# Down projection by seven block products in a stage of its own, behind the gate and up rounds

## The chip, the core and the metric

The kernel runs on one core of a Trainium2 chip. The metric is the device time of one launch in microseconds (us), median of the runs; lower is better. All data are float32. Where a matrix product is needed, each operand is cut into a rounded part ("hi", ScalarE) and the rest ("lo", VectorE), and three matmuls hi·hi, lo·hi and hi·lo stand for one.

## What is computed

The reference is one inference step of a decoder layer for 2048 prompt tokens and 64 sample tokens, width 1024. The change is in its last third, the feed-forward part with 2816 inner columns:

```python
h2 = rms_norm(x, norm_ffn_w)
g, u = jnp.split(h2 @ w_ffn_in, 2, axis=-1)
...
gc = conv_b + gp[:, 0:T] * conv_w[0] + gp[:, 1:T + 1] * conv_w[1] + gp[:, 2:T + 2] * conv_w[2]
x = x + (jax.nn.silu(gc) * u) @ w_down
```

`gp` is `g` with two earlier rows in front; the convolution runs along the tokens.

## The kernel before

There are three blocks: attention, a recurrent memory (mLSTM), and `late`, which holds the output projection and the feed-forward part. `late` writes one hand-made instruction order for each engine, with semaphores between them; nothing is scheduled by a planner. Each engine runs its own list strictly in order, and SyncE (SP) issues nearly all transfers in order too: an instruction or a DMA that waits holds up all that is behind it on its engine.

The tokens are in three groups (`GROUPS`): group 0 has 512 prompt and 64 sample tokens, groups 1 and 2 have 768 prompt tokens each. The 2816 inner columns are taken 256 at a time, so a group has 11 rounds (`NP`), 33 in all. A round has a gate unit (u = 0) and an up unit (u = 1). Each unit is a 2 by 2 block product done with seven block products instead of eight (`PRODUCTS`, a Strassen–Winograd form): block sums of the activations are made once (`A_SUMS`), those of the weights in each round by GpSimd (`sums_b`, four TENSOR_TENSOR of 128x512, lines 3177 to 3183). A product is 4 chunks times 3 matmuls with half the group's tokens as the moving side (384 columns, 288 in group 0). "P0" to "P6" are the seven products of a unit.

Around the unit (lines of the profile):

- `round_b` (ScalarE, L2794) and `split_b` (VectorE, L2969) cut the four pieces of the weights into hi and lo.
- `keep_first` (ScalarE, L2826) and five `combine` (VectorE, L2997) take the products out of PSUM into `gp` (gate) and, later in the round, into the same buffer for up. P3 may start only after combine 0, P5 after combine 1, P6 after combine 2, since they reuse the bank.
- `conv_head` (ScalarE), `tap` (VectorE, L3009, two instructions for each x) and `silu_of` (ScalarE) make the convolved gate in `t`; `gate` (GpSimd, L3191, two instructions) multiplies it by up, `heads` and `tails` copy a few columns.
- `project_down` (TensorE, L114 to L116) runs the down projection of the round before, between the two units: for every token tile and each of two halves of 512 output columns (12 items in a large group, 10 in group 0), 2 chunks times 3 matmuls of 512 columns. `add` (VectorE, L3023) adds each item from PSUM to `acc`, which holds the whole output of the group.
- At a change of group, `load_next_a` loads seven blocks of activations of the next group (786 KB each); `turn_over`, and down items kept back for this (`ahead`), lie beside it.

The weights of the next gate unit are loaded after P6 of the gate unit (`load_gate`), into the same buffer.

## Time and profile before

| | |
|---|---|
| three runs, median (lowest, highest) | 2337.79 us (2336.33, 2346.86) |
| span of the profiled execution | 2333.3 us |
| median of the runs less that span | 4.5 us |
| granted TensorE clock over the span | 0.995 |
| TensorE busy | 98% |
| VectorE, ScalarE, GpSimd busy | 66%, 36%, 40% |
| DMA traffic | 247 MB, mean 106 GB/s |

The span runs from the first to the last instruction of the profiled execution. The feed-forward part takes it from about 890 us to the end. A busy TensorE is not the same as TensorE at its peak: matmuls overlap, and the distance between two starts tells their true price.

### The profile page before, as it was taken

How to read it: one execution, taken by the hardware profiler on the slowest of the kernel's cores; microseconds unless marked ns; L12 is line 12 of the kernel's file. 1: busy time of each engine (PE TensorE's matmuls, PEld its weight loads, DVE VectorE, ACT ScalarE, POOL GpSimd, SP SyncE). 2: the span in 40 equal slices, each digit the busy share in tenths (PEclk: the TensorE clock that was granted, in tenths of full speed). 3: DMA queues.
4: the chain of work that ended last, by engine and by line, in shares of the span. 5: the costliest groups of instructions: out<-in, count | busy, mean ns of one | idle time of the engine just before them, and what ended most of it. 6: DMA issues, size and time to landing. Idle time of an engine off the chain costs nothing.

```text
span 2333.3 us, 34616 instructions
## 1 busy us (share of the span) xinstructions
PE 2278.3 (98%) x13687; PEld 2017.3 (86%) x13687; DVE 1543.1 (66%) x2404; ACT 851.5 (36%) x1457; POOL 928.2 (40%) x724
## 2 busy tenths in 40 slices
PE   7999999999999998999999999999999999999999
PEld 6889878888777887888888899999999999999997
DVE  5666655665673546777777867666768776667665
ACT  4555622222232334333344433233334333333331
POOL 4333312222120437464544554345436343444351
PEclk9999989999999999999999999999999999999999
DMA  7433222221154555222222622221224422221221
GB/s 278 161 128 110 93 61 103 82 82 61 39 197 135 189 180 193 82 91 91 73 91 95 242 72 73 72 66 61 73 73 167 163 72 73 73 71 56 73 73 73
DMA packets 152955, 247.43 MB, mean 106 GB/s; under 512 B 18523, under 2 KB 114551, under 8 KB 150727
## 3 DMA queue, kind: packets, MB, share of 16 engines
q1 hardware_dynamic: 152763, 245.16, 30.9%
q8 instruction: 109, 1.79, 0.3%
q14 instruction: 51, 0.42, 0.1%
q0 software_dynamic: 32, 0.07, 0.0%
HBM read 189.28 MB, written 56.87 MB: 105 GB/s over the span
## 4 chain that ended last, share of the span: by engine, by line
PE 74%; DVE 4%; POOL 3%; DMA 2%; issue 2%; ACT 0%; SPq 0%; POOLq 0%; DVEq 0%; ACTq 0%
PE bank L114 13%; PE bank L115 12%; PE bank L116 12%; PE bank L2685 11%; PE bank L2686 11%; PE bank L2687 11%; DMA late_b_raw<-in_w_ffn_in_dram 2%; DVE late_t L3009 1%; DVE late_acc L3023 1%; POOL late_t_raw L3177 1%; DVE late_act_lo L2979 1%; PE bank L1626 1%; PE bank L1630 1%; PE bank L2628 1%; PE bank L2637 1%
## 5 line engine op out<-in xcount | busy, mean ns | idle before, releaser
L2997 DVE TENSOR_TENSOR late_gp<-bank,late_gp 128x384 f32<-128x384 f32 (+1 forms) x330 | 172.2, 522 | 327.4 <-PE bank L2687 327.2
L2685 PE MATMUL bank<-late_a_hi,late_b_hi 128*128 128x384 f32 (+1 forms) x1056 | 342.5, 324 | 1.8 <-ACT late_gp L2826 1.2
L2686 PE MATMUL bank<-late_a_lo,late_b_hi 128*128 128x384 f32 (+1 forms) x1056 | 341.2, 323 | 0.0
L2687 PE MATMUL bank<-late_a_hi,late_b_lo 128*128 128x384 f32 (+1 forms) x1056 | 340.1, 322 | 0.0
L3191 POOL TENSOR_TENSOR late_t<-late_t,late_gp 128x768 f32<-128x768 f32 (+1 forms) x66 | 132.2, 2021 | 509.3 <-DVE late_gp L2997 509.3
L114 PE MATMUL bank<-late_d_hi,late_act_hi 128*128 128x512 f32 (+1 forms) x724 | 283.5, 392 | 8.7 <-DVE late_acc L3023 5.2
L115 PE MATMUL bank<-late_d_lo,late_act_hi 128*128 128x512 f32 (+1 forms) x724 | 282.1, 390 | 0.0
L116 PE MATMUL bank<-late_d_hi,late_act_lo 128*128 128x512 f32 (+1 forms) x724 | 282.0, 390 | 0.0
L2685 PE MATMUL bank<-late_a_hi,late_t_hi 128*128 128x384 f32 (+1 forms) x792 | 259.6, 328 | 14.1 <-DVE late_gp L2997 14.0
L3023 DVE TENSOR_TENSOR late_acc<-bank,late_acc 128x512 f32<-128x512 f32 (+1 forms) x374 | 242.5, 679 | 34.5 <-PE bank L116 34.0
L2686 PE MATMUL bank<-late_a_lo,late_t_hi 128*128 128x384 f32 (+1 forms) x792 | 256.2, 324 | 0.0
L2687 PE MATMUL bank<-late_a_hi,late_t_lo 128*128 128x384 f32 (+1 forms) x792 | 255.4, 323 | 0.0
L2826 ACT ACTIVATE late_gp<-bank 128x384 f32<-128x384 f32 (+1 forms) x132 | 61.2, 464 | 491.1 <-PE bank L2687 490.5
L2685 PEld LDWEIGHTS bank<-late_a_hi,late_b_hi 128*128 128x128 f32 x1056 | 198.1, 188 | 4.6 <-issue 2.4
L2686 PEld LDWEIGHTS bank<-late_a_lo,late_b_hi 128*128 128x128 f32 x1056 | 198.3, 188 | 1.6
L2687 PEld LDWEIGHTS bank<-late_a_hi,late_b_lo 128*128 128x128 f32 x1056 | 198.4, 188 | 0.0
L3177 POOL TENSOR_TENSOR late_t_raw<-late_b_raw 128x512 f32<-128x512 f32 x66 | 102.4, 1552 | 181.1 <-DMA late_b_raw<-in_w_ffn_in_dram 181.0
L2969 DVE TENSOR_TENSOR late_b_lo<-late_b_raw,late_b_hi 128x1024 fp32r<-128x1024 f32 x132 | 164.8, 1249 | 11.7 <-POOL late_t_raw L3183 11.7
L114 PEld LDWEIGHTS bank<-late_d_hi,late_act_hi 128*128 128x128 f32 (+1 forms) x724 | 133.5, 184 | 42.5 <-DVE late_acc L3023 9.9
L2685 PEld LDWEIGHTS bank<-late_a_hi,late_t_hi 128*128 128x128 f32 x792 | 149.0, 188 | 21.5 <-issue 15.3
L114 PE MATMUL bank<-att_next_hi,att_next_hh 128*128 128x512 f32 (+1 forms) x384 | 158.8, 413 | 2.1 <-DVE ml_vx L1941 2.1
L116 PEld LDWEIGHTS bank<-late_d_hi,late_act_lo 128*128 128x128 f32 (+1 forms) x724 | 133.6, 184 | 31.1
(358 smaller groups left out, 5032.2 us busy)
## 6 DMA issues: line engine op xcount, KB each, us to landing
late_b_raw<-in_w_ffn_in_dram SPq DMA_DIRECT2D x66, 1024.0 KB, 5.1
late_d_raw<-in_w_down_dram SPq DMA_DIRECT2D x32, 1024.0 KB, 4.9
att_next_hh<-h_parts SPq DMA_DIRECT2D x16, 1024.0 KB, 4.8
late_a_raw<-h_parts SPq DMA_DIRECT2D x14, 768.0 KB, 6.0
att_x<-in_x_prompt_dram SPq DMA_DIRECT2D x16, 512.0 KB, 5.1
h_parts<-att_h_hi SPq DMA_DIRECT2D x16, 512.0 KB, 3.1
h_parts<-att_h_lo SPq DMA_DIRECT2D x16, 512.0 KB, 4.6
late_x<-in_x_prompt_dram SPq DMA_DIRECT2D x16, 512.0 KB, 3.6
```

The costliest lines, as they stand in the source:

```text
L114: nc.tensor.matmul(out, a_hi, b_hi, start=first, stop=False)
L115: nc.tensor.matmul(out, a_hi, b_lo, start=False, stop=False)
L116: return nc.tensor.matmul(out, a_lo, b_hi, start=False, stop=last)
L2685: nc.tensor.matmul(out, w_h, hi[:, c, :], start=first, stop=False, skip_group_check=True)
L2686: nc.tensor.matmul(out, w_h, lo[:, c, :], start=False, stop=False, skip_group_check=True)
L2687: ins_ = nc.tensor.matmul(out, w_l, hi[:, c, :], start=False, stop=last, skip_group_check=True)
L2826: nc.scalar.activation(dst, bank[0][:, 0:G.H], ACT.Copy).then_inc(c_act, 1)
L2969: nc.vector.tensor_tensor(lo, raw, hi.bitcast(F32), ALU.subtract).then_inc(b_split, 1)
L2997: nc.vector.tensor_tensor(dst, bk, src, ALU.add).then_inc(c_dve, 1)
L3023: nc.vector.tensor_tensor(sl, bank[8 - RING + N % RING][0:rows, :], sl, ALU.add).then_inc(added, 1)
L3177: nc.gpsimd.tensor_tensor(tt(T3), b(1, 1), b(0, 1), ALU.subtract).then_inc(b_summed, 1)
L3191: nc.gpsimd.tensor_tensor(t[:, x, 0:G.TG], t[:, x, 0:G.TG], whole(G, x), ALU.mult).then_inc(act_made, 1)
```

## The change

The down projection leaves the rounds. The kernel gets two stages.

Stage one is the 33 rounds with the gate and up units only. The up unit has PSUM banks of its own (3 to 5) and a buffer of its own (`up`), `t` is double, and the raw weights go through a buffer of their own (`c_raw`), so that the gate weights of the next round are loaded once the gate unit's last piece of this round is split. In each round VectorE makes four sums of blocks of the activations (`sum_act`), and SP stores seven blocks (three parts and four sums) to the DRAM tensor `act_parts`. `store_act` stands ahead of the load of the next up weights on SP. The sample tokens keep a small down projection in the rounds (`sample_down`, 12 matmuls), which group 0 alone needs.

Stage two is the down projection of all 2048 prompt tokens as a 2 by 2 block product (two halves of the tokens by two of the output columns, summed over two halves of the inner columns) in seven products. Each product is 11 turns; a turn loads one block of activations (512 KB) and one block of `w_down` (256 KB, more where a sum is needed), cuts them into hi and lo and runs 8 token tiles times 3 matmuls of 512 columns, one PSUM bank for each tile. After 11 turns the eight banks are added to the output (`add_y`, `keep_u`, `sum_x`).

```diff
-            for i in range(NP):
-                r = (G, i)
-                unit(r, 0)
-                if i == NP - 1:
-                    project_down(before(r), range(G.ahead))
-                elif before(r) is not None:
-                    project_down(before(r), range(before(r)[0].NI))
-                unit(r, 1)
-            project_down((G, NP - 2), range(G.ahead, G.NI))
...
+                unit(r, 0)
+                if G.index == 1 and i == 0:
+                    turn_conv_s()
+                    pe.wait_ge(rows_kept, 2)
+                unit(r, 1)
+                p = before(r)
+                if p is not None and p[0].sample:
+                    sample_down(p)
...
+        def down_turn(n):
+            m, i = divmod(n, NP)
+            s = n % RINGS
+            pe.wait_ge(y_split, 2 * n + 2)
+            for j in range(HJ):
...
+                a = slice(j * P, (j + 1) * P)
+                ins_ = mm3(nc, bank[j][:, :], y_hi[s][:, a], y_lo[s][:, a], e_hi[s][:, :], e_lo[s][:, :], i == 0, i == NP - 1)
...
+        for n in range(NDOWN):
+            down_turn(n)
```

VectorE, in a round (`p` is the round before, `nxt` the next; `late_a` is the last round of a group):

```diff
+            combine(r, 0, 4)
+            sum_act(p, 0)
+            sum_act(p, 1)
+            tap(r, 0)
+            combine(r, 1, 0)
+            sum_act(p, 2)
+            sum_act(p, 3)
+            tap(r, 1)
+            if p is not None and p[0].sample:
+                split_d(p, 1)
+            combine(r, 1, 1)
+            split_b(nxt, 0, 0)
+            if late_a:
+                split_a(nxt[0], 0)
...
+            combine(r, 1, 2)
```

GpSimd, and SP:

```diff
         def sums_b(r, u):
-            pool.wait_ge(b_in[u], 16 * (r[0].index * NP + r[1] + 1))
+            w_prod(pool, before(r), 7 * u + 6)
+            pool.wait_ge(b_in[u], 16 * (turn(r) + 1))
...
+        def load_b(u, r):
+            if turn(r) >= 1:
+                w_split(sp, before(r), 4 * u + 3)
...
+                    load_b(0, after(r))
...
+                    store_act(before(r))
+                    load_b(1, after(r))
...
+            w_made(sp, r, 1)
+            sp.dma_start(a_dram[0:2, i, :, cols].rearrange("m p n -> p m n"), t_of(r)[:, :, 0:G.PH]).then_inc(landed, 16)
+            sp.dma_start(a_dram[2, i, :, cols], act_part(r, 1, 1)).then_inc(landed, 16)
+            w_sums(sp, r, 3)
+            sp.dma_start(a_dram[3:7, i, :, cols].rearrange("m p n -> p m n"),
+                         s_act[:, 0:4 * G.PH].rearrange("p (m n) -> p m n", m=4)).then_inc(landed, 16)
```

What VectorE has in a round of group 1, from the last gate combine (in before) or the last two (in the change) on. Before:

```order
L2997 TENSOR_TENSOR late_gp<-bank,late_gp 128x384
L3009 SCALAR_TENSOR_TENSOR late_t<-late_gp,late_cc,late_t 128x768 x2
L3023 TENSOR_TENSOR late_acc<-bank,late_acc 128x512
L3009 SCALAR_TENSOR_TENSOR late_t<-late_gp,late_cc,late_t 128x768 x2
L3023 TENSOR_TENSOR late_acc<-bank,late_acc 128x512 x3
L2969 TENSOR_TENSOR late_t_lo<-late_t_raw,late_t_hi_7668 128x512
```

In the change:

```order
L3173 TENSOR_TENSOR late_gp<-bank,late_gp 128x384 x2
L3155 TENSOR_TENSOR late_s_act<-late_t_7679 128x384
L3155 TENSOR_TENSOR late_s_act<-late_s_act,late_t_7679 128x384
L3185 SCALAR_TENSOR_TENSOR late_t_7680<-late_gp,late_cc,late_t_7680 128x768 x2
L3173 TENSOR_TENSOR late_up<-bank,late_up 128x384
L3155 TENSOR_TENSOR late_s_act<-late_t_7679 128x384
L3155 TENSOR_TENSOR late_s_act<-late_t_7679,late_s_act 128x384
L3185 SCALAR_TENSOR_TENSOR late_t_7680<-late_gp,late_cc,late_t_7680 128x768 x2
```

The first `late_up<-bank` row is combine 0 of the up unit; ahead of it now stand two sums and two taps, where the whole down projection of a round stood between gate and up before.

What GpSimd has in a round of group 1 (7679 and 7680 are the two buffers of `t`, 7675 and 7676 those of `c_raw` for gate and up). Before:

```order
L3191 TENSOR_TENSOR late_t<-late_t,late_gp 128x768 x2
L3196 COPY late_cc<-conv_cols 128x40
L3200 COPY late_gp<-halo 128x2x2
L3177 TENSOR_TENSOR late_t_raw<-late_b_raw 128x512
L3179 TENSOR_TENSOR late_b_raw<-late_b_raw 128x4x128
L3181 TENSOR_TENSOR late_t_raw<-late_b_raw 128x512
L3183 TENSOR_TENSOR late_t_raw<-late_b_raw,late_t_raw 128x512
L3215 COPY halo<-late_gp 128x4
```

In the change:

```order
L3371 TENSOR_TENSOR late_t_raw<-late_c_raw_7676,late_t_raw 128x512
L3379 TENSOR_TENSOR late_t_7680<-late_t_7680,late_up 128x768 x2
L3384 COPY late_cc<-conv_cols 128x40
L3388 COPY late_gp<-halo 128x2x2
L3403 COPY halo<-late_gp 128x4
L3365 TENSOR_TENSOR late_t_raw<-late_c_raw_7675 128x512
L3367 TENSOR_TENSOR late_c_raw_7675<-late_c_raw_7675 128x4x128
L3369 TENSOR_TENSOR late_t_raw<-late_c_raw_7675 128x512
L3371 TENSOR_TENSOR late_t_raw<-late_c_raw_7675,late_t_raw 128x512
```

The sums of the up weights moved ahead of the gates; those of the next gate weights (7675) follow the tails directly, and wait for P6 of the gate unit instead of for a transfer issued after P6.

VectorE in the last round of group 1, in the change, from combine 1 of the up unit on:

```order
L3173 TENSOR_TENSOR late_up<-bank,late_up 128x384
L3130 TENSOR_TENSOR late_b_lo<-late_c_raw_7675,late_b_hi_7665 128x8x128
L3121 TENSOR_TENSOR late_a_lo<-late_a_raw,late_a_hi 128x1536
L3173 TENSOR_TENSOR late_up<-bank,late_up 128x384
L3130 TENSOR_TENSOR late_t_lo<-late_t_raw,late_t_hi_7667 128x512
L3121 TENSOR_TENSOR late_a_lo<-late_a_raw,late_a_hi 128x1536
```

Here the split of a newly loaded activation block stands ahead of combine 2; before, the first such split stood behind combine 3.

## Rows read from the trace of the kernel before

**Rows 1.** Page: span, and busy time of TensorE.

```profile
span 2333.3 us, 34616 instructions
PE 2278.3 (98%) x13687; PEld 2017.3 (86%) x13687; DVE 1543.1 (66%) x2404; ACT 851.5 (36%) x1457; POOL 928.2 (40%) x724
```

**Rows 2.** Page: the chain that ended last, shares of the span by engine.

```profile
PE 74%; DVE 4%; POOL 3%; DMA 2%; issue 2%; ACT 0%; SPq 0%; POOLq 0%; DVEq 0%; ACTq 0%
```

**Rows 3.** Waits of TensorE, 890 to 2328 us: total, times, longest.

```profile
PE bank L2685 <- DVE late_gp L2997: 14.4, 16, 2.7
PE bank L114 <- DVE late_acc L3023: 5.2, 10, 1.0
PE bank L114 <- DVE late_d_lo L2974: 3.5, 2, 2.7
PE bank L2685 <- ACT late_gp L2826: 1.2, 1, 1.2
```

**Rows 4.** Timeline of TensorE: start us, duration; where its kind of work changes.

```profile
1130.27 0.29 PE L2685 MATMUL bank<-late_a_hi,late_b_hi 128*128 128x288 f32 x1
...
1153.49 0.40 PE L114 MATMUL bank<-late_d_hi,late_act_hi 128*128 128x512 f32 x1
...
1167.98 0.29 PE L2685 MATMUL bank<-late_a_hi,late_b_hi 128*128 128x288 f32 x1
...
1556.93 0.34 PE L2685 MATMUL bank<-late_a_hi,late_b_hi 128*128 128x384 f32 x1
...
1586.58 0.39 PE L114 MATMUL bank<-late_d_hi,late_act_hi 128*128 128x512 f32 x1
...
1602.90 0.34 PE L2685 MATMUL bank<-late_a_hi,late_b_hi 128*128 128x384 f32 x1
```

**Rows 5.** Timeline of VectorE in one round of group 1.

```profile
1585.12 1.22 DVE L2969 TENSOR_TENSOR late_b_lo<-late_b_raw,late_b_hi 128x1024 fp32r<-128x1024 f32 x1
1586.78 0.56 DVE L2997 TENSOR_TENSOR late_gp<-bank,late_gp 128x384 f32<-128x384 f32 x1 [0.44 <-PE bank L2687]
1587.25 2.06 DVE L3009 SCALAR_TENSOR_TENSOR late_t<-late_gp,late_cc,late_t 128x768 f32<-128x768 f32 x2
...
1593.61 1.50 DVE L2969 TENSOR_TENSOR late_t_lo<-late_t_raw,late_t_hi 128x512 fp32r<-128x512 f32 x1
1595.03 1.27 DVE L3023 TENSOR_TENSOR late_acc<-bank,late_acc 128x512 f32<-128x512 f32 x2
1596.22 1.21 DVE L2969 TENSOR_TENSOR late_t_lo<-late_t_raw,late_t_hi 128x1024 fp32r<-128x1024 f32 x1
```

**Rows 6.** Timeline of GpSimd in the same round.

```profile
1570.35 4.16 POOL L3191 TENSOR_TENSOR late_t<-late_t,late_gp 128x768 f32<-128x768 f32 x2 [17.81 <-DVE late_gp L2997]
...
1593.27 1.28 POOL L3179 TENSOR_TENSOR late_b_raw<-late_b_raw 128x512 f32<-128x512 f32 x1
1594.63 1.63 POOL L3181 TENSOR_TENSOR late_t_raw<-late_b_raw 128x512 f32<-128x512 f32 x1
1596.34 2.25 POOL L3183 TENSOR_TENSOR late_t_raw<-late_b_raw,late_t_raw 128x512 f32<-128x512 f32 x1
```

**Rows 7.** Timeline, group 0: a combine of VectorE, and the matmul that waits for it.

```profile
1146.48 0.45 DVE L2997 TENSOR_TENSOR late_gp<-bank,late_gp 128x288 f32<-128x288 f32 x1
...
1147.08 0.38 PE L2685 MATMUL bank<-late_a_hi,late_t_hi 128*128 128x288 f32 x1 [0.71 <-DVE late_gp L2997]
```

**Rows 8.** Page: DMA issues, KB each, median us to landing.

```profile
late_b_raw<-in_w_ffn_in_dram SPq DMA_DIRECT2D x66, 1024.0 KB, 5.1
...
late_x<-in_x_prompt_dram SPq DMA_DIRECT2D x16, 512.0 KB, 3.6
```

**Rows 9.** Windows: the change from group 1 to 2, two slices of its loads.

```profile
1770.40:1836.35 65.95, 63.66 (x313) 56.19 (x313) 60.26 (x64) 30.92 (x33) 30.48 (x17) 1.00 0.53 183
...
1786.00:1790.00 4.00, 4.00 (x25) 4.00 (x24) 2.69 (x5) 3.69 (x3) 0.00 (x0) 1.00 1.01 331
1794.00:1798.00 4.00, 3.98 (x18) 2.98 (x17) 4.00 (x6) 0.84 (x1) 3.23 (x1) 1.00 0.98 335
```

**Rows 10.** Groups by line: split and rounding of an activation block.

```profile
L2961 DVE TENSOR_TENSOR late_a_lo<-late_a_raw,late_a_hi 128x1536 fp32r<-128x1536 f32 x14 | 28.2, 2023 | 0.0
...
L2784 ACT ACTIVATE late_a_hi<-late_a_raw 128x1536 fp32r<-128x1536 f32 x14 | 20.7, 1484 | 7.0 <-DMA late_a_raw<-h_parts 6.9
```

**Rows 11.** Timeline: the last matmul.

```profile
2327.72 0.40 PE L116 MATMUL bank<-late_b_hi,late_act_lo 128*128 128x512 f32 x1
```

More of the change, by code:

```diff
@@ L2615, in _ @@
-        for j in range(groups[-1].ntile):
-            store_y(groups[-1], j)
+                if G.index == 1 and i == 0:
+                    store_conv_s()
+                    load_acc_s()
+                if G.index == 1 and i == 2:
+                    store_y_s()
+                if i == NP - 1 and r != LAST:
+                    H = groups[G.index + 1]
+                    if G.index == 0:
+                        w_h_out(sp, final)
+                        w_s_out(sp, final.pair)
+                        x1_out.wait(sp, final)
+                        x1_out.wait(sp, final - 1)
+                    load_next_a(H)
@@ L2832, in conv_head @@
             w_cdve(act, r, 3 + x)
-            w_aspl(act, before(r), x)
-            nc.scalar.activation(t[:, x, 0:G.TG], whole(G, x), ACT.Identity, scale=cc[:, x, CC - 2:CC - 1],
+            if x == 0 and turn(r) > 1:
+                w_act_out(act, before(r, 2))
+                if before(r, 2)[0].sample:
+                    w_aspl(act, before(r, 2), 0)
+            nc.scalar.activation(t_of(r)[:, x, 0:G.TG], whole(G, x), ACT.Identity, scale=cc[:, x, CC - 2:CC - 1],
                                  bias=cc[:, x, CC - 1:CC]).then_inc(t_made, 1)
@@ new lines, in step @@
+            keep_first(r, 1, 0)
+            round_b(nxt, 0, 0)
+            silu_of(r, 0)
+            if p is not None and p[0].sample:
+                round_d(p, 1)
+            keep_first(r, 1, 1)
+            if late_a:
+                round_a(nxt[0], 0)
+            silu_of(r, 1)
+            if nxt is None:
+                for n in range(RINGS):
+                    round_turn(n)
+            round_b(nxt, 0, 1)
+            if late_a:
+                round_a(nxt[0], 1)
+            round_b(nxt, 0, 2)
@@ L3073, in step @@
-            for s in range(5):
-                combine(r, 1, s)
-                if s < 4:
-                    split_b(nxt, 0, s)
-                if i == NP - 1 and nxt is not None and s >= 3:
-                    split_a(nxt[0], (A11, S2)[s - 3])
-        def turn_over(G):
-            H = groups[G.index + 1]
-            for n in range(G.ahead, G.NI):
-                add((G, NP - 2), n)
-                if n == G.ahead + 1:
-                    split_a(H, A12)
-                if n == G.ahead + 3:
-                    split_a(H, S3)
+                split_acts(p)
@@ L3124, in _ @@
                 step((G, i))
-            if G is not groups[-1]:
-                turn_over(G)
-        G = groups[-1]
-        for x in range(2):
-            split_d(LAST, x)
-        for q in range(3):
-            for n in range(max(G.ahead, 4 * q), 4 * q + 4):
-                add(before(LAST), n)
-            for x in range(2):
-                split_act(LAST, x, q)
-        for n in range(G.NI):
-            add(LAST, n)
+        split_turn(2)
+        split_turn(3)
+        for n in range(4):
+            sum_act(LAST, n)
+        for n in range(RINGS, NDOWN):
+            m, i = divmod(n, NP)
+            split_turn(n)
+            if i == 1 and m:
+                for j in range(HJ):
+                    add_y(m - 1, j)
+        for j in range(HJ):
+            add_y(6, j)
     @block.gpsimd
```

694 lines of the change are left out of this document (416 added, 278 removed).

## Prediction, written before the changed kernel ran

> **What bounds the kernel now.** I read the page first: TensorE is busy 98% of a span of 2333.3 us [rows 1], and the chain that ended last runs on it for 74% of the span, with no other engine above 4% [rows 2]. So only two things can change the time: how much TensorE has to do, and how long it stands. The waits of TensorE over the feed-forward part, 890 to 2328 us, come to 24.3 us in all, of which 14.4 are for VectorE's combines [rows 3]. The timeline gives the true price of a matmul, from the distance between starts: the 72 of 512 columns in a large round take 16.32 us, 0.2267 each; the 168 of 384 columns take 29.65 us, so a product of twelve takes 2.12. In group 0 a round is 23.22 us of units, with one wait of 0.71 in them [rows 4, 7], so 22.5 without it and 1.61 a product, and then 14.49 of down projection. A large round is 45.97 us, a round of group 0 37.71.
>
> **What the change removes.** The prompt's down projection was 11 rounds times 32 (8, 12 and 12) items times 6 = 2112 matmuls. It becomes 77 turns times 24 = 1848. The sample's 132 stay. 264 fewer at 0.2267 are 59.8 us. Of the 24.3 us of waits [rows 3] about 20 are tied to the old order (the wait of 0.71 in each round of group 0, waits for `add`, and those at the changes of group); the rest belongs to the first round, where the first up weights come late, and stays. That is 80 us to be gained if TensorE never stands in the new order.
>
> **What it takes away from TensorE's neighbours.** A large round shrinks to 29.65 us, one of group 0 to 22.5 + 12 x 0.2267 = 25.2. The down projection, 16.32 us between the gate and up units, was what VectorE and GpSimd worked under. The sums of work alone still fit. In a large round VectorE has ten combines (0.48 each, by the starts at 1586.78 and 1587.25), 8.1 us of weight splits, 4.1 us of taps [rows 5] and about 2 us of new sums: 19 of 29.65. GpSimd has eight sums at 1.36 and 4.16 us of gates [rows 6], 16 with its copies.
>
> The two do not work side by side, though. At 1593.27 GpSimd begins a sum of 1.28 us. VectorE's split of 512 columns begins at 1593.61 and takes 1.50: it ends 0.56 after GpSimd's end. GpSimd's next begins at 1594.63, takes 1.63 and ends 1.2 after that split; its fourth sum, begun 0.12 after a VectorE split of 1.21, takes 2.25 instead of 1.28 [rows 5, 6]. Instructions of VectorE with two inputs in SBUF and those of GpSimd go one after the other, and each time the one that waits is next. The two adds of 1595.03, whose one input is in PSUM, take 1.27 together beside a GpSimd sum and are not slowed. The Trainium skill says the same (SBUF — State Buffer, "Who interferes with whom"): the shared port pair is an exclusive lock, and the second one fully blocks. It does not say who goes next where both have work queued; the rows do. If a collision only shared bandwidth, the stalls below would be near nothing and the first rival would be the forecast.
>
> **A large round, walked through.** P6 of the gate unit ends at a time I call 0. Combine 4 runs from 0.2 to 0.7. GpSimd's sums for the next gate weights were held back before by a transfer issued only now; in the change the weights are there and P6 is what they wait for, so they start at 0.25. VectorE's list ahead of combine 0 of the up unit is two sums of 384 columns (0.42 each, by 0.56 for 512), then two taps (0.87 each; 2.06 the pair with its start). All have two SBUF inputs. The turns: GpSimd to 1.53, sum to 1.95, GpSimd to 3.15, sum to 3.6, GpSimd to 4.8, tap to 5.65, GpSimd to 6.85, tap to 7.7. Combine 0 starts at 7.7, and the matmul behind it starts 0.6 after a combine's start [rows 7], 0.7 for the wider one: 8.4. P3 of the up unit could have started at 3 x 2.12 = 6.35. **TensorE stands 2.05 us.** In the gate unit the gates of the round before (2.08 each) lie across splits 1 and 2 of the up weights, and combine 2 behind them comes 0 to 0.8 us late by who wins the first turn; with up weights that land late (SP stores the four sums first, after the fourth sum at about +10) I take 0.65. Together 2.7 us for each of 20 ordinary large rounds, 54 us.
>
> **A round of group 0** has shorter products but the same weight work, plus the two splits of `w_down` (1.1 us each) and the copies of the sample columns. The split of `w_down` stands ahead of combine 4, and each tap has a small sample tap behind it that takes a turn too. The same walk: GpSimd's first sum starts 1.85 after P6, combine 0 at 8.75, the matmul at 9.35 against 3 x 1.61 = 4.8: 4.5 us. Combine 1 of the up unit stands behind two more sums, four taps and the second split of `w_down`: 1.0 us. Combine 2 of the gate unit: 0.9. Together 6.4 us in each of 10 rounds, 64 us.
>
> **The two changes of group.** Before, down items lay beside the loads; the stretch from 1770.40 to 1836.35 has 2.3 us in which TensorE is not busy [rows 9]. Now the activation loads stand on SP behind the stores and the up weights, about 10 us after P6. Ahead of the end of the first block are 0.8 MB of stores, 1 MB of weights and 0.8 MB of the block; at 331 GB/s, which is what the queue gives when full [rows 9], that is 8 us, then rounding 1.48 and a split of 1.7 to 2.0 [rows 10]. But VectorE has that split ahead of combine 2 of the up unit, so P6 starts at about +22 instead of +15: 7 to 8 us. The other blocks come 2.4 us apart, with rounding and split each in line, and cost 3 to 4 more in the next gate unit. 11 us each, 22 us.
>
> **The second stage.** A turn is 24 x 0.2267 = 5.44 us, 77 of them 419 us. For each turn VectorE has 1.1 + 0.6 us, ScalarE 1.6, GpSimd at most two sums and two additions of 1.3: all fit. The ring of four leaves 16.3 us from a freed slot to its use; 512 KB lands in 3.6 [rows 8], rounding and splits take 3, so there is room. The tight place is the third product (m = 2): 1.31 MB a turn, 16 more loads and stores of 262 KB in its 60 us, 18.6 MB in all: 310 GB/s of the 331 seen. There the split that stands ahead of the adds comes 11 to 12 us after its slot is freed, where TensorE wants the bank at 10.9. I take 8 us for the stage, between 2 (only the adds at six changes of product) and 25 (that product at 220 GB/s takes 85 us instead of 60; a single weight load, 1 MB in 5.1 us [rows 8], makes 205 GB/s). The Trainium skill (DMA: Bandwidth & Descriptors, "Bandwidth") has 1 MB in 6.15 us; here it lands in 5.1, and by the page's figure the up weights would be a microsecond later in each round, some 10 to 20 us on the whole, which is an estimate from that page and not in the sum. The tail behind the last matmul (2327.72 of 2333.3 [rows 11]) is again one add and a store: no change.
>
> **The sum.** -59.8 - 20 + 54 + 64 + 22 + 8 = +68 us: a span of 2401.5. The three runs' median lies 4.5 us above the profiled span, so 2406 us.
>
> **The rivals.**
> - *The collisions cost little: faster.* If VectorE is ahead by one turn, or the weights come so late that the sums miss the taps as they do now (GpSimd starts them at 1591.9, when the taps are over [rows 5, 6]), 80 us of gain meets some 10 us in group 0, 8 at the changes of group and 4 in the second stage: -58, 2280 us. For it speaks that all sums of work fit (19 of 29.65). Against it: nothing in the new order delays those sums. The balance tips at 80 us of stalls, 2.4 us for each of the 33 rounds, if nothing stands elsewhere.
> - *Half of it.* The walk is right in group 0, but in large rounds a VectorE instruction gets in ahead of GpSimd's first sum and another two while GpSimd waits on its own semaphore (0.08 between its sums): 1 us instead of 2.7, 34 us less: 2372 us, the lower edge of my own case.
> - *A loop through SP: much slower.* The up weights of the next round stand behind the store that waits for the fourth sum. If they land 2 to 3 us after the round's end, GpSimd and ScalarE start late, and everything behind in order: 20 x 2.5 on top, 2456 us.
> - *No gain, no loss:* stalls of 70 to 90 us in all, as a mixture of the first two.
>
> **How the numbers follow.** A measurement of this kernel tells about 0.5% (12 us) from no change. The forecast, slower by 1.5 to 4% (2370 to 2440), gets 0.60 together with its half case; much slower 0.12; no change 0.08; faster 0.20, since 30 us of error in one walk times 22 or 10 rounds is easy to make, though the walk's largest term (four GpSimd sums ahead of combine 0) is plain. The range from 2282 to 2445 leaves out the far part of the slow rival and the best part of the fast one; the likeliest case alone is 2370 to 2440.
>
> **What the profile would show.** A first stage of rounds of 32.3 us (large) and 31.6 (group 0), against 29.65 and 25.2 if I am wrong; TensorE waiting for VectorE's combine into `late_up`, once a round for 2 us and 4.5 in group 0; GpSimd's four sums at 1.9 to 2.2 us instead of 1.28 just behind P6; two gaps of 7 us at the changes of group, before P6 of an up unit; a second stage of 420 to 430 us with 5.44 us a turn and a mean of 0.2267 a matmul, its waits in the third product. The prediction fails if rounds stay under 30.5 us, or if the second stage is bound by transfers.

## Result and the profile after

The changed kernel takes 2395.73 us (median of 4 runs, 2391.7 to 2397.84), the one before 2338.13: a ratio of 1.0246, 95% interval 1.0229 to 1.0263. The profiled execution has a span of 2396.1 us against 2333.3, 62.8 more. The page of the profile, against [rows 1, 2]:

```profile
span 2396.1 us, 34477 instructions
PE 2255.7 (94%) x13423; PEld 1994.9 (83%) x13423; DVE 1651.3 (69%) x2271; ACT 901.9 (38%) x1524; POOL 1025.2 (43%) x811
...
PE 56%; DVE 11%; issue 9%; POOL 7%; DMA 2%; ACT 1%; SPq 0%; DVEq 0%; POOLq 0%; ACTq 0%
```

The 264 matmuls are gone. TensorE's share of the chain fell from 74% to 56%, and what took its place is VectorE and GpSimd. The waits of TensorE from 880 us to the end, against [rows 3]:

```profile
PE bank L2803 <- DVE late_up L3173: 89.5, 37, 8.0
PE bank L2803 <- DVE late_gp L3173: 18.8, 28, 5.7
...
```

109 us instead of 24, nearly all for a combine of VectorE, and five sixths of it in the up unit. Where they stand is in the timeline of TensorE. Apart from the start (9.6 us before 940 us) and a few waits of 0.6 us, there is one wait in each large round, one in each round of group 0, and two at each change of group. These rows are one of group 0, then large rounds and the change from group 1 to 2:

```profile
1221.48 0.37 PE L2803 MATMUL bank<-late_a_hi,late_t_hi 128*128 128x288 f32 x1 [3.52 <-DVE late_up L3173]
...
1527.43 0.41 PE L2803 MATMUL bank<-late_a_hi,late_t_hi 128*128 128x384 f32 x1 [1.66 <-DVE late_up L3173]
...
1559.23 0.41 PE L2803 MATMUL bank<-late_a_hi,late_t_hi 128*128 128x384 f32 x1 [1.66 <-DVE late_up L3173]
...
1591.03 0.41 PE L2803 MATMUL bank<-late_a_hi,late_t_hi 128*128 128x384 f32 x1 [1.66 <-DVE late_up L3173]
1605.52 0.66 PE L2803 MATMUL bank<-late_a_hi,late_b_hi 128*128 128x384 f32 x1 [8.01 <-DVE late_up L3173]
1621.49 0.66 PE L2803 MATMUL bank<-late_a_hi,late_t_hi 128*128 128x384 f32 x1 [5.74 <-DVE late_gp L3173]
...
1640.56 0.41 PE L2803 MATMUL bank<-late_a_hi,late_t_hi 128*128 128x384 f32 x1 [1.65 <-DVE late_up L3173]
```

The wait before 1527.43 is that of P3 of the up unit. From it to the same wait at 1559.23 is one large round, 31.80 us. The two timelines around it, VectorE first, answer to [rows 5, 6]:

```profile
1519.57 0.56 DVE L3173 TENSOR_TENSOR late_gp<-bank,late_gp 128x384 f32<-128x384 f32 x1 [0.94 <-PE bank L2805]
1520.04 1.28 DVE L3155 TENSOR_TENSOR late_s_act<-late_t 128x384 f32<-128x384 f32 x1
1521.43 1.47 DVE L3155 TENSOR_TENSOR late_s_act<-late_s_act,late_t 128x384 f32<-128x384 f32 x1
1522.82 4.00 DVE L3185 SCALAR_TENSOR_TENSOR late_t<-late_gp,late_cc,late_t 128x768 f32<-128x768 f32 x2
1526.74 0.55 DVE L3173 TENSOR_TENSOR late_up<-bank,late_up 128x384 f32<-128x384 f32 x1
```

```profile
1519.62 1.30 POOL L3365 TENSOR_TENSOR late_t_raw<-late_c_raw 128x512 f32<-128x512 f32 x1 [0.73 <-PE bank L2805]
1520.99 1.49 POOL L3367 TENSOR_TENSOR late_c_raw<-late_c_raw 128x512 f32<-128x512 f32 x1
1522.56 1.49 POOL L3369 TENSOR_TENSOR late_t_raw<-late_c_raw 128x512 f32<-128x512 f32 x1
1524.12 1.88 POOL L3371 TENSOR_TENSOR late_t_raw<-late_c_raw,late_t_raw 128x512 f32<-128x512 f32 x1
```

GpSimd's four sums begin as soon as P6 is done. The two activation sums of VectorE take 1.28 and 1.47 us where the same instruction takes 0.55 alone, the pair of taps 4.00 instead of 2.06, and combine 0 stands behind them. The windows by stage, for the granted clock (third number from the right):

```profile
945.00:1215.00 270.00, 239.84 (x1600) 227.78 (x1600) 242.53 (x294) 121.72 (x169) 163.31 (x141) 0.94 0.42 140
...
1280.00:1590.00 310.00, 292.84 (x1641) 286.52 (x1639) 261.91 (x250) 120.70 (x154) 184.12 (x130) 1.00 0.34 109
1590.00:1650.00 60.00, 43.36 (x222) 42.22 (x223) 49.68 (x47) 26.49 (x30) 23.28 (x14) 0.89 0.52 181
...
1960.00:2396.00 436.00, 431.02 (x1883) 352.35 (x1882) 215.92 (x218) 135.55 (x171) 140.93 (x89) 1.00 0.58 200
```

In group 0 and at the changes of group the clock is below 1, while in the kernel before it was 1.00 from 945 us to the end. The second stage starts at 1965.74 and its last matmul at 2390.98: 425.6 us with its end, with one wait of 0.3 us and the DMA engines 58% busy.

### The profile page after: what moved, and what is told of

It reads as the page before. It is cut to its first block, busy times and chain, and to the rows that moved or that the text cites. A ratio compares the mean times of both kernels' runs of the same rounds, so it can differ in the third digit from the quotient of the medians.

```text
span 2396.1 us, 34477 instructions
## 1 busy us (share of the span) xinstructions
PE 2255.7 (94%) x13423; PEld 1994.9 (83%) x13423; DVE 1651.3 (69%) x2271; ACT 901.9 (38%) x1524; POOL 1025.2 (43%) x811
## 4 chain that ended last, share of the span: by engine, by line
PE 56%; DVE 11%; issue 9%; POOL 7%; DMA 2%; ACT 1%; SPq 0%; DVEq 0%; POOLq 0%; ACTq 0%
PE bank L114 12%; PE bank L115 12%; PE bank L116 12%; PE bank L2803 6%; PE bank L2805 5%; PE bank L2804 5%; DVE late_t L3185 3%; DVE late_s_act L3155 2%; POOL late_t_raw L3369 2%; POOL late_c_raw L3367 2%; DVE late_gp L3173 2%; DVE late_t_lo L3130 1%; POOL late_t_raw L3365 1%; POOL late_t_raw L3371 1%; DVE late_t L3188 1%
## 5 line engine op out<-in xcount | busy, mean ns | idle before, releaser
L114 PE MATMUL bank<-late_e_hi,late_y_a_hi 128*128 128x512 f32 x616 | 241.7, 392 | 0.3 <-DVE late_up L3173 0.3
L116 PE MATMUL bank<-late_e_hi,late_y_a_lo 128*128 128x512 f32 x616 | 241.9, 393 | 0.0
L115 PE MATMUL bank<-late_e_lo,late_y_a_hi 128*128 128x512 f32 x616 | 241.0, 391 | 0.0
L3130 DVE TENSOR_TENSOR late_t_lo<-late_t_raw,late_t_hi 128x512 fp32r<-128x512 f32 (+1 forms) x132 | 200.9, 1522 | 51.8 <-POOL late_t_raw L3371 49.6
L3201 DVE TENSOR_TENSOR late_y_a_lo<-late_y_a_raw,late_y_a_hi 128x1024 fp32r<-128x1024 f32 x77 | 114.0, 1480 | 153.6 <-ACT late_y_a_hi L2989 153.6
L3130 DVE TENSOR_TENSOR late_b_lo<-late_c_raw,late_b_hi 128x1024 fp32r<-128x1024 f32 x128 | 210.9, 1664 | 0.2 <-ACT late_b_hi L2930 0.2
L3185 DVE SCALAR_TENSOR_TENSOR late_t<-late_gp,late_cc,late_t 128x768 f32<-128x768 f32 (+1 forms) x132 | 176.5, 1337 | 2.3
L2930 ACT ACTIVATE late_b_hi<-late_c_raw 128x1024 fp32r<-128x1024 f32 x128 | 134.6, 1052 | 79.2 <-PE bank L2805 75.9
L114 PE MATMUL bank<-att_next_hi,att_next_hh 128*128 128x512 f32 (+1 forms) x384 | 159.9, 416 | 2.1 <-DVE ml_vx L1941 2.1
L115 PE MATMUL bank<-ahead_ml_w_lo,att_next_hh 128*128 128x512 f32 (+1 forms) x384 | 154.1, 401 | 0.0
L116 PE MATMUL bank<-att_next_hi,att_next_hh 128*128 128x512 f32 (+1 forms) x384 | 153.2, 399 | 0.0
```

Of the source, the lines that this page charges most:

```text
L114: nc.tensor.matmul(out, a_hi, b_hi, start=first, stop=False)
L115: nc.tensor.matmul(out, a_hi, b_lo, start=False, stop=False)
L116: return nc.tensor.matmul(out, a_lo, b_hi, start=False, stop=last)
L2930: nc.scalar.activation(hi, raw, ACT.Copy).then_inc(b_rounded, 1)
L3130: nc.vector.tensor_tensor(lo, raw, hi.bitcast(F32), ALU.subtract).then_inc(b_split, 1)
L3185: ins_ = nc.vector.scalar_tensor_tensor(tb, gp[:, x, HEAD - s:HEAD - s + G.pn], col, tb, ALU.mult, ALU.add)
```

## Experiments

Each time stands beside runs of the kernel before on the same chip; the ratio is to these, with its 95% interval. A combine is an add of one PSUM and one SBUF input on VectorE.

**1. Combine 0 of the up unit ahead of the activation sums.**

```diff
             combine(r, 0, 4)
-            sum_act(p, 0)
-            sum_act(p, 1)
             tap(r, 0)
             combine(r, 1, 0)
+            sum_act(p, 0)
+            sum_act(p, 1)
```

> The two first sums of blocks go behind combine 0 of the up unit on VectorE; nothing else is changed. Theory (turns at the shared port): in a large round combine 0 then stands behind two taps and two or three of GpSimd's four sums instead of all four, so it starts about 4.5 us after P6 and TensorE's wait of 1.64 us before P3 of the up unit is gone in 20 rounds: large rounds of about 30.1 us instead of 31.8. In group 0 the four small taps still take turns with all four GpSimd sums, so the wait there falls only from 3.5 to about 2.8 us. Sum 33 + 7: about 2356 us. Rival (the weights or stores come late through the queue of SyncE): the round is held elsewhere, and the wait only moves; 2390 to 2400 us.

2376.76 us, 1.0159 (1.0137 to 1.0181): 19 us less than the changed kernel, half of what I expected. The waits of a large round, 31.2 us instead of the 30.1 expected, are now these:

```profile
1506.31 0.42 PE L2803 MATMUL bank<-late_a_hi,late_b_hi 128*128 128x384 f32 x1 [0.42 <-DVE late_gp L3173]
1519.50 0.41 PE L2803 MATMUL bank<-late_a_hi,late_t_hi 128*128 128x384 f32 x1 [0.42 <-DVE late_up L3173]
```

The wait of 1.66 before P3 is gone; one of 0.42 came before P5, for combine 1, which is now behind all four sums and a tap. The price of the queue ahead of a combine is real. Only the next combine in line inherits part of it. GpSimd's first sum now waits for something else too, the load of its weights:

```profile
1524.45 2.33 POOL L3365 TENSOR_TENSOR late_t_raw<-late_c_raw 128x512 f32<-128x512 f32 x1 [8.90 <-DMA late_c_raw<-in_w_ffn_in_dram]
```

**2. GpSimd's sums held until combine 0 is done.**

```diff
             w_prod(pool, before(r), 7 * u + 6)
+            if u == 0:
+                w_cdve(pool, before(r), 5)
             pool.wait_ge(b_in[u], 16 * (turn(r) + 1))
```

> GpSimd's four sums for the next gate weights wait for combine 0 of the up unit too. Theory (turns): combine 0 now comes in time, the wait before P3 is gone (1.64 and 3.5 us), but the same four sums then lie across the two other sums of blocks and the second tap pair, and combine 1 comes 12 us after P6 instead of 10.6 less: a wait of about 2 us before P5 of the up unit takes its place in large rounds, 1 to 4 us in group 0. The time stays within 15 us of the changed kernel: 2385 to 2410 us. Rival (only the place of the collision ahead of combine 0 costs): all waits of late_up are gone, 33 + 35 us faster, about 2330 us.

2392.79 us, 1.0233 (1.0207 to 1.0259). In a large round combine 0 is in time; the taps now meet the sums, and combine 1 behind them is 0.9 us late (about 2 expected). In group 0 the wait grows from 3.5 to 4.5 us. VectorE, then GpSimd:

```profile
1528.48 4.01 DVE L3185 SCALAR_TENSOR_TENSOR late_t<-late_gp,late_cc,late_t 128x768 f32<-128x768 f32 x2
1532.41 0.55 DVE L3173 TENSOR_TENSOR late_up<-bank,late_up 128x384 f32<-128x384 f32 x1
```

```profile
1526.66 1.47 POOL L3367 TENSOR_TENSOR late_t_raw<-late_c_raw 128x512 f32<-128x512 f32 x1 [5.54 <-PE bank L2805]
1528.21 1.50 POOL L3369 TENSOR_TENSOR late_c_raw<-late_c_raw 128x512 f32<-128x512 f32 x1
1529.79 1.88 POOL L3371 TENSOR_TENSOR late_t_raw<-late_c_raw 128x512 f32<-128x512 f32 x1
1531.75 1.88 POOL L3373 TENSOR_TENSOR late_t_raw<-late_c_raw,late_t_raw 128x512 f32<-128x512 f32 x1
```

It takes both: the same taps cost 4 us wherever GpSimd's sums lie beside them, and TensorE waits for whatever combine is behind.

**3. The splits of the next A behind all combines of the last round.**

```diff
             split_b(nxt, 0, 0)
-            if late_a:
-                split_a(nxt[0], 0)
...
             split_b(nxt, 0, 3)
             if late_a:
-                split_a(nxt[0], 3)
+                for n in range(4):
+                    split_a(nxt[0], n)
```

> At a change of group the four splits of activation blocks go behind combine 4 of the up unit, instead of between the combines. Theory (the split that waits for a load holds combine 2): the wait of 7 to 8 us before P6 is gone, but the next group's first product still waits for the first block, which lands when it did; so of 7.1 + 3.5 and 8.0 + 5.7 us about 6 to 8 us are saved in all: 2388 us. Rival (order of the splits is the whole cause): the waits at both changes vanish, 20 us saved: 2375 us. Other rival (the loads are the whole cause): no change, 2395 us.

2390.84 us, 1.0219 (1.0199 to 1.024): 5 us less than the changed kernel, where 6 to 8 were expected. The two waits of the change from group 1 to 2 become one gap of 14.8 us between matmul starts (1593.01 to 1607.79) in place of gaps of 8.3 and 6.1. The late loads, and not only the order of the splits, make the wait.

**4. The places of ring slots 1 and 2 exchanged** (each turn of the second stage reads its operands from one of four slots).

```diff
-    at_y_a = (at_w, at_w + 8 * D, at_b_hi0, at_b0)
+    at_y_a = (at_w, at_b_hi0, at_w + 8 * D, at_b0)
```

(and likewise for the weights of the slots)

> Second stage: the places in SBUF of ring slots 1 and 2 (blocks of activations and of w_down, hi and lo) are exchanged. In the changed kernel turns 4k and 4k+1 take 5.44 us and turns 4k+2 and 4k+3 take 5.56 and 5.60, though no matmul waits. If the place of the operands sets this, turns 4k+1 and 4k+3 are the slow ones now, and the time is unchanged. If it is the place in the sequence, or what other engines do at that time, 4k+2 and 4k+3 stay slow.

2397.8 us (2 runs), 1.0248. In the changed kernel turns in slots 0 to 3 take 5.46, 5.44, 5.56 and 5.60 us with no wait in them; here 5.44, 5.57, 5.45 and 5.59. The slow turns went with the place of the operands. The starts of matmuls of one kind, eight to a turn, show the two paces in the changed kernel, 5.58 and 5.44 us for eight (each from the middle of one turn to the middle of the next):

```profile
2001.51 0.40 PE L114 MATMUL bank<-late_e_hi,late_y_a_hi 128*128 128x512 f32 x1
...
2007.09 0.40 PE L114 MATMUL bank<-late_e_hi,late_y_a_hi 128*128 128x512 f32 x1
...
2013.33 0.39 PE L114 MATMUL bank<-late_e_hi,late_y_a_hi 128*128 128x512 f32 x1
...
2018.77 0.39 PE L114 MATMUL bank<-late_e_hi,late_y_a_hi 128*128 128x512 f32 x1
```

Why a place should cost 2 to 3% stays open. Waits are excluded, since none is there. A difference in transfers is unlikely: the DMA engines are about as busy in the turns of every slot, 0.56 to 0.59 of the time.

**5. SP's queue: loads ahead of stores.**

```diff
-                    store_act(before(r))
                     load_b(1, after(r))
+                    if i < NP - 1 or r == LAST:
+                        store_act(before(r))
...
                     load_next_a(H)
+                    store_act(before(r))
```

> The changed kernel with one thing moved on SP's queue: the load of a unit's weights goes ahead of the four stores of the activations' sums, and at a change of group the loads of the next group's A piece go ahead of the stores too. Theory (at a change of group the 1 MB of A loads is late because it is issued behind the stores and shares the DMA engines with them and with the weights): a large round stays at 31.8 us, since its two waits come from the sums on the vector and GpSimd engines; the two waits at each change of group (7.1 and 3.5, 8.0 and 5.7 us) become 4 to 5 us shorter at each change, with some clock regained after them: 2385 us, between 2380 and 2391. Rival (the bytes at the change fill the DMA engines, whatever their order): no change within 2 us, 2396. Second rival (the late stores hold back the next round's sums, since these overwrite what is stored): the large round grows by over 0.3 us and the time is above 2402.

2381.99 us, 1.0193 (1.0176 to 1.021): as expected. Large rounds stay at 31.8. The start of the second stage comes 15.9 us earlier (1949.85). Some 11.5 of that come from the two changes of group. Another 1.9 are there before the first round (its first matmul starts at 886.66 instead of 888.51), and the rest lies in group 0.

**6. Combines and taps ahead of the sums**, with that SP queue.

```diff
             combine(r, 0, 3)
+            combine(r, 0, 4)
+            tap(r, 0)
+            combine(r, 1, 0)
+            tap(r, 1)
+            combine(r, 1, 1)
             if p is not None and p[0].sample:
                 split_d(p, 0)
                 split_acts(p)
-            combine(r, 0, 4)
             sum_act(p, 0)
             sum_act(p, 1)
-            tap(r, 0)
-            combine(r, 1, 0)
-            sum_act(p, 2)
-            sum_act(p, 3)
-            tap(r, 1)
...
-            combine(r, 1, 1)
+            combine(r, 1, 2)
             split_b(nxt, 0, 0)
...
-            combine(r, 1, 2)
...
+            sum_act(p, 2)
+            combine(r, 1, 3)
+            sum_act(p, 3)
```

> The order on SP of the run beside it, and on the vector engine the combines of the up unit and the taps placed ahead of the activation sums: combine 4 of the gate unit, tap 0, combine 0, tap 1, combine 1, then sums 0 and 1, combine 2, the first split of the next round with the first subtraction of A, sum 2, combine 3, sum 3. Theory (the wait is the queue of short sums in front of combines on the vector engine; nothing else is short by more than 0.5 us): the large round goes from 31.8 to 30.0 to 30.5 us, a group-0 round from 30.5 to 28 to 29, the changes of group cost some 6 us each: 2396 - 20 x 1.5 - 10 x 2 - 8 = 2338, between 2325 and 2350. Rival one (the wait only moves behind: with the sums later, the gate unit's combines of the next round or the weight splits are late in their place): large rounds stay above 31.2 and the time is above 2370. Rival two (the loop over SP, in which the weights of the next round are loaded only when the unit is done, takes over, as the wait of the GpSimd sums for the load in the first experiment hints): waits fall by half, 2350 to 2370.

2369.33 us, 1.0134 (1.0118 to 1.015): 31 us above the forecast of 2338. The large round is 30.37 us, as the theory has it: 1.43 less. The rest I had not foreseen. Group 0 gains nothing, since each round now waits 1.4 us for the splits that I had moved back, and the second stage begins with a wait of 6.8. Rival two has the time (2350 to 2370), but not the reason: these waits are for splits that stand late in VectorE's order, or for loads behind the stores at the end of stage one (see run 9).

**7. Those splits put back in group 0's rounds.**

```diff
+            if p is not None and p[0].sample:
+                split_d(p, 0)
+                split_acts(p)
             combine(r, 0, 4)
             tap(r, 0)
             combine(r, 1, 0)
             tap(r, 1)
+            if p is not None and p[0].sample:
+                split_d(p, 1)
             combine(r, 1, 1)
```

> The reordered kernel with one thing put back: the splits of the sample's down weights and of its activations stand again ahead of combine 4 of the gate unit, and the second half of the down weights' split behind tap 1, in group 0's rounds alone. Theory (in the reordered kernel the wait of 1.4 us for these splits in each group-0 round, and 5.9 us at the change of group 0, took what the combines gave): 11 waits, 18.8 us in all, go, but the combines of the up unit get 1.2 + 0.3 us of splits back in front of them in each round, of which half shows: 2369 - 18.8 + 6 = 2356, between 2348 and 2363; the large rounds stay at 30.4 us. Rival (in group 0 the vector engine itself is the bound, 305 us busy of 340, and it only trades one wait for another): the time stays above 2364.

2365.93 us, 1.0113 (1.0098 to 1.0129). The rival's time holds: the waits of 1.4 us are gone, and group-0 rounds still go from 30.5 to 30.7.

**8. And combine 0 ahead of the fifth split of A** at a change of group.

```diff
             if turned:
+                combine(r, 0, 0)
                 split_a(G, 4)
             if p is not None:
                 split_b(r, 1, 0)
-            combine(r, 0, 0)
+            if not turned:
+                combine(r, 0, 0)
```

> The kernel of the run beside it, and in the first round of groups 1 and 2 combine 0 of the gate unit stands ahead of the fifth split of A and the first split of the weights on the vector engine. Theory (after the reordering the wait of 5.5 us before P3 at a change of group is for a combine that stands behind splits, whose product was done 4 us earlier): the wait falls to 1 to 2 us at each of the two changes, and the clock at half speed after it with it: 5 to 10 us below the run beside it; with that one at 2356 this is 2348, and not below the kernel of before. Rival (the fifth split of A is then late for P4 in its place): within 3 us of the run beside it.

2361.68 us, 1.009 (1.0076 to 1.0104): 4 us less than run 7, under the 5 to 10 expected. The wait before P3 of the gate unit fell from 5.4 to 2.5 us at the first change of group and from 5.5 to 4.2 at the second, not to 1 to 2. The waits in group 0, 945 to 1220 us, of run 6 and then of run 8:

```profile
PE bank L2805 <- DVE late_up L3175: 17.9, 9, 2.3
PE bank L114 <- DVE late_d_lo L3136: 12.4, 9, 1.4
PE bank L2805 <- DVE late_gp L3175: 9.9, 9, 1.1
```

```profile
PE bank L2805 <- DVE late_up L3175: 23.5, 8, 3.0
PE bank L2805 <- DVE late_gp L3175: 4.9, 9, 0.6
```

40.2 us of waits against 28.4, and the rounds are no shorter. The windows say why, again in that order:

```profile
945.00:1215.00 270.00, 231.68 (x1593) 214.33 (x1592) 247.70 (x291) 120.00 (x168) 178.34 (x142) 0.99 0.41 138
```

```profile
945.00:1215.00 270.00, 241.62 (x1596) 228.01 (x1596) 240.98 (x291) 121.49 (x168) 174.15 (x142) 0.94 0.41 137
```

The clock is 0.99 with many waits of at most 2.3 us, and 0.94 with one of 3.0 in a round. What was won in waiting went into slower matmuls: 5% of some 240 us is 12 us, the whole difference.

**9. The split of turn 1 behind the last combine.**

```diff
-            if nxt is None:
-                split_turn(1)
             split_b(nxt, 0, 2)
...
             combine(r, 1, 4)
+            if nxt is None:
+                split_turn(1)
```

> The last kernel above with one step moved: at the end of the last round the split of the second down turn stands behind combine 4 of the up unit, no longer ahead of it. Theory (in the reordered kernels the split of the second turn waits 6.9 us for a load that stands behind the store of the sums on SP's queue, and holds combine 4, for which the second stage's first product waits 6.8 us): this wait goes, and the clock at half speed after it: 2361.7 - 7 to 9 = 2354. Rival (turn 1 is then late by the same, since its load is no earlier): a wait of 1.5 to 3 us at turn 1 in its place, since turn 0 fills 5.5 us: 2356 to 2358.

2363.4 us, 1.0113 (1.0099 to 1.0127): no gain, as in the rival, whose size I had too small. The wait of 6.8 us comes back whole, 7.3 us at turn 1:

```profile
1932.35 0.79 PE L114 MATMUL bank<-late_e_hi,late_y_a_hi 128*128 128x512 f32 x1 [7.27 <-ACT late_rows_p L2985]
```

The load of turn 1 is behind the store of the sums on SP's queue, so the order on VectorE decided nothing. SP issues the store at 1920.46 and the load right behind it, when the second stage is about to start:

```profile
1920.46 0.37 SPq L2569 DMA_DIRECT2D act_parts<-late_s_act  x1
1920.99 0.39 SPq L2617 DMA_DIRECT2D late_y_a_raw<-act_parts  x1
```

**10. The activation sums on GpSimd**, behind its sums for the next gate weights; otherwise run 9.

```diff
             sums_b(after(r), 0)
+            for n in range(4):
+                sum_act(p, n)
```

(on GpSimd, and the calls on VectorE taken out)

> The kernel of the run beside it, and the four activation sums of a round are made by the GpSimd engine, behind its sums for the next gate weights, and not by the vector engine. Theory (group-0 rounds are bound by the vector engine, which is busy 305 of 340 us there; the four sums are 1.9 us of a round's 27 there): group-0 rounds fall from 30.7 by 1 to 1.9 us, large rounds by at most 0.3 us since they wait 0.8 us in all: 2354 - 10 to 19 - 0 to 6 = 2338, level with the kernel before. Rival (the two engines take turns over the same operands, so that the sums cost the splits on the vector engine in time what they cost it before, and the gates on GpSimd come later): no gain, 2350 to 2360.

2340.66 us (11 runs), 1.0018 (1.0009 to 1.0027): 23 us less. It is level with the kernel before. The sizes come in other places than I had them: group-0 rounds are 30.2 us, but three of them 31.3, so 0.3 less on average; large rounds are 0.45 less (29.91, where 29.65 is all that TensorE has to do), and the wait of 7.3 before turn 1 is gone, since the sums and their store come earlier.

**11. Group 0: combine 0 ahead of tap 0, combine 1 between the taps.** (In the other groups the order stays.)

```diff
-                tap(r, 0)
                 combine(r, 1, 0)
+                tap(r, 0)
+                combine(r, 1, 1)
                 tap(r, 1)
                 split_d(p, 1)
-                combine(r, 1, 1)
```

> The kernel with the sums on GpSimd, and in group 0's rounds combine 0 of the up unit stands ahead of tap 0, and combine 1 between the two taps, on the vector engine. Theory (what is left in a group-0 round is one wait of 2.9 us before P3 of the up unit, for a combine behind the taps, whose four instructions take 6 us there while GpSimd sums run beside them): the wait falls to 0 to 0.5 us, group-0 rounds from 30.2 to 27.5 to 28.5 us; 2340.7 - 10 x 2.2 = 2319, between 2312 and 2326, and so below the kernel before by 0.5 to 1.1%. Rival (the vector engine is full there, so that the splits at the end of the round are late in its place): above 2332.

2338.13 us (12 runs), 0.9992 (0.998 to 1.0004): 2.5 us less than run 10, 6 by the ratios, and not the 21 expected. The wait of 2.9 before P3 fell to 0.7, and one of 2.1 before P6 came in its place, 30.4 us in 19 waits instead of 31.9 in 13. Rounds are 30.1 us on average, against 30.5 in run 10. The rival has the time (above 2332), but what came late is combine 2 behind tap 1, and not the splits at the end of the round.

**12. And combine 2 ahead of tap 1.**

```diff
                 combine(r, 1, 1)
+                combine(r, 1, 2)
                 tap(r, 1)
```

> The kernel of the run before, and in group 0's rounds combine 2 of the up unit stands right behind combine 1, ahead of tap 1. In the run before, the wait of 2.9 us before P3 of the up unit went and one of 2.1 us before P6 came in its place, for combine 2 behind tap 1; the product it adds was done 4 us earlier. Theory (with both combines out of the way nothing else is late by more than 0.8 us): group-0 rounds from 29.7 to 27.5 us, the granted clock of group 0 from 0.96 to 0.98 or more since no wait there is longer than 1 us; 2338.1 - 10 x 2.1 = 2317, between 2311 and 2325, 0.9% below the kernel before. Rival (the vector engine has no slack left there, so that a third place is late, most likely the first splits of the next gate weights): above 2330.

2359.14 us, 1.0089 (1.0076 to 1.0103): 21 us more instead of 21 less. The up unit has no wait over 0.7 now. The next gate unit has one of 3.5 in each round, with the splits of its weights, and the combine behind them, in the way of GpSimd's sums:

```profile
1146.75 3.65 DVE L3132 TENSOR_TENSOR late_t_lo<-late_t_raw,late_t_hi 128x512 fp32r<-128x512 f32 x2
1150.32 0.45 DVE L3159 TENSOR_TENSOR late_up<-bank,late_up 128x288 f32<-128x288 f32 x1
1150.69 4.29 DVE L3132 TENSOR_TENSOR late_b_lo<-late_c_raw,late_b_hi 128x1024 fp32r<-128x1024 f32 x2
```

The same two splits of `late_t_lo` took 1.82 us in run 11:

```profile
1126.89 1.82 DVE L3132 TENSOR_TENSOR late_t_lo<-late_t_raw,late_t_hi 128x512 fp32r<-128x512 f32 x2
```

The granted clock of group 0 fell to 0.92 (945 to 1215 us), from 0.96 in run 11. And the rounds alternate between 31.7 and 32.9 us though the wait is 3.5 us in each. The matmul behind the wait tells which:

```profile
994.90 0.37 PE L2805 MATMUL bank<-late_a_hi,late_t_hi 128*128 128x288 f32 x1 [3.48 <-DVE late_gp L3159]
...
1026.63 0.58 PE L2805 MATMUL bank<-late_a_hi,late_t_hi 128*128 128x288 f32 x1 [3.48 <-DVE late_gp L3159]
```

The sample's down projection of these rounds starts at 983.68, 1015.40 and 1048.37: 31.72 us with the matmul of 0.37 in it, 32.97 with that of 0.58. The windows of two such rounds:

```profile
986.51:1018.25 31.74, 27.34 (x181) 25.57 (x180) 26.90 (x30) 13.67 (x20) 22.93 (x21) 0.95 0.39 129
1018.25:1051.22 32.97, 28.58 (x182) 26.80 (x180) 26.90 (x30) 13.67 (x20) 22.92 (x21) 0.90 0.38 124
```

The clock falls in both, and for about twice as long in the second. The longer fall costs 1.25 us more than the shorter one.

## Why the prediction was right, and where it was not

The time, 2395.7, is 10 us under the 2406 predicted, and slower was the right side. Half of the 10 us is the way from the span to the time: I added 4.5 us to the profiled span, and here the median lies 0.4 us under it. By its terms, on spans (62.8 us measured, 68 predicted):

- **Removed work, -59.8**: right; 13423 matmuls are 264 fewer, and turns of the second stage that are not slowed take 5.44 to 5.46 us.
- **Large rounds, 2.7 us each**: the mechanism is right, down to the order of turns: sum, sum, two taps against four GpSimd sums, combine 0 last. Combine 0 starts 7.4 us after P6 ends (7.7 predicted). GpSimd's four sums took 1.30 to 1.88 us, not 1.9 to 2.2. Measured 31.80 - 29.65 = 2.15, of which 1.82 before P3 (2.05 predicted) and 0.35 before P6 of the gate unit (0.65). Over 20 rounds 43 us, not 54. Run 1 shows that the queue ahead of combine 0 is the cause, run 2 that GpSimd's sums are what makes it long, run 6 that with the activation sums behind combines 0 and 1 the round is 30.4.
- **Rounds of group 0, 6.4 us each**: 30.6 on average, 5.4 above 25.2, and so close, but as a sum of two other things. The waits are 3.7 us (4.5 before P3 predicted, 3.5 measured; of the 1.0 and the 0.9 at other places hardly anything came). The other 1.7 is matmuls at a lower clock: 0.94 of 270 us. This the prediction did not have.
- **Changes of group, 11 us each**: too small. From 1591.03 to 1640.56 are 49.5 us, a large round and 17.7 more; the change from group 0 to 1 costs as much. The waits are 13.6 above a normal round's: 8.0 before P6 as predicted (7 to 8), but 5.7 instead of 3 to 4 in the gate unit. The last 4 us are the clock, 0.89 of 60 us. Run 5 took some 11.5 us off the two changes by the order on SP's queue alone, so "behind the stores and the up weights" was right, and what lies in front on the queue could be chosen.
- **The second stage, 8 us over 419**: the size is about right (6.6), the reason wrong. I put it into the third product's transfers and the adds. Its DMA engines are 58% busy and nothing waits; every other pair of turns is 0.12 to 0.16 us slow by the place of its operands (run 4).
- **What cancelled**: 11 us too much in large rounds, some 27 in group 0's waits and 1.4 in the second stage, against some 25 us of clock and 5 of waits at the changes of group that were left out: 9 less than predicted. The spans say 5. Most of the other 4 us lies ahead of the change: the first matmul of the rounds starts at 888.51, against 884.79 before, and in the runs above anywhere from 882.1 to 890.6. That the sum came so near is in part luck: the mechanism and the size of a large round were right, but the clock was missing altogether, and too much waiting in group 0 stood in its place.

Of the rivals, "faster" needed the sums to miss the taps; they start 0.05 us after combine 4 does. "Half of it" is where run 1 stands. The loop through SP was seen only after run 1 had shortened the rest: there GpSimd's first sum waits for `late_c_raw`, where in the changed kernel it waits for P6.

Runs 11 and 12 show what the walk through one round could not: in group 0 none of the orders tried here got rid of the collisions. Each reordering moved them onto the next instruction of VectorE with two SBUF inputs, and onto the next combine in line. The queue on SP (run 5, 14 us), the orders of runs 6 to 8 (20 us) and 2 us of work in each round taken off VectorE (run 10, 23 us) together gave back all that the change had lost, and no more: TensorE still stands 63.8 us in run 10 (38.8 and 16.8 of them for combines of the up and the gate unit), about what the 264 matmuls were worth.

## What to carry to other kernels

Work that leaves the critical engine is worth its time only if its neighbours don't live under it: here the down projection, 16.3 us of each large round, was also the cover for VectorE and GpSimd. When an order on one engine is changed, ask for each waiting instruction what stands ahead of it, and after each repair look for the next one in line before pricing it: in runs 1, 2, 6, 7, 9, 11 and 12 a wait went and another came behind it. Look at the longest wait too, not only at the sum: 28 us of waits with one of 3 us in each round cost here as much as 40 us in waits of at most 2.3.

## What the runs showed of the hardware

- The clock of TensorE falls during a long wait, or right behind it. These windows of the changed kernel lie across the ends of waits of 7.1, 8.0 and 5.7 us, which end at 1234.42, 1605.52 and 1621.49. The clock is at half, 1.2 instead of 2.4 GHz, and the first matmul of 384 columns behind the wait takes 0.66 us, where it takes 0.41 behind a wait of 1.66.

```profile
1230.00:1236.00 6.00, 1.58 (x7) 1.61 (x8) 3.85 (x4) 5.37 (x6) 0.00 (x0) 0.50 0.98 378
1603.00:1609.00 6.00, 3.48 (x11) 3.51 (x12) 5.85 (x6) 6.00 (x8) 0.00 (x0) 0.52 1.03 401
1619.00:1625.00 6.00, 3.51 (x11) 3.54 (x12) 6.00 (x4) 2.47 (x3) 6.00 (x3) 0.50 0.00 0
```

  Behind the wait of 1.66 us in each large round it stays at 1.00. With one wait of 3.5 us in a round it fell in every round of run 12, to 0.95 and 0.90 over the two rounds shown there. In the changed kernel, too, it fell in group 0's rounds, but not in this stretch, which has a wait of 3.52 us that ends at 1067.95. So the length of the wait alone doesn't decide it.

```profile
1065.00:1096.00 31.00, 25.73 (x180) 24.20 (x180) 28.61 (x35) 13.66 (x19) 19.83 (x17) 1.00 0.39 132
```

- VectorE's instructions with two SBUF inputs and GpSimd's take turns, at every place that the runs moved them to: a pair of taps 4.0 us beside GpSimd and 2.06 alone, a pair of splits 3.65 and 1.82. The adds with a PSUM input keep their 0.55 us (0.45 for 288 columns) throughout. The Trainium skill (SBUF — State Buffer, "Who interferes with whom") has both: an instruction of VectorE with two SBUF inputs contends with a GpSimd instruction that reads SBUF, and one with at most one SBUF input, outside the modes that use both ports, does not. The rows agree.
- 24 matmuls of 512 columns take 5.44 to 5.46 us with their operands in two of the ring's places and 5.56 to 5.60 in the others, with no wait between them.
